# The order of sixteen query tiles in a causal attention pass: long and short tiles in turn

**Profile.** The page is one execution under the profiler, slowest core; times in us unless marked ns, Lnnn a source line. Parts: engine busy times, 40 slices in busy tenths (PEclk is TensorE's granted clock), DMA queues, the critical chain, the costliest instruction groups (busy, mean ns, idle before and its releaser), DMA issues. The chain is left out here.

```text
span 1588.7 us, 29416 instructions
## 1 busy us (share of the span) xinstructions
PE 1507.8 (95%) x11204; PEld 1214.3 (76%) x11204; DVE 950.2 (60%) x2639; ACT 797.1 (50%) x1112; POOL 450.6 (28%) x572
## 2 busy tenths in 40 slices
PE   6999999999999999999999789999999959999998
PEld 5788888877788888888888566777777737777776
DVE  4423212225677777777777489888888856544432
ACT  4334323334756656566556366656666643433320
POOL 2333233324244645645645200000000012322210
PEclk9999999999999999999999779999999979999999
DMA  8533443355411111111011422100000038865642
GB/s 303 215 127 113 159 159 133 112 193 191 154 35 61 35 41 61 34 41 61 35 41 35 148 85 81 54 27 15 14 15 15 21 122 284 271 195 190 216 156 68
DMA packets 83116, 171.49 MB, mean 108 GB/s; under 512 B 9378, under 2 KB 20386, under 8 KB 82978
## 3 DMA queue, kind: packets, MB, share of 16 engines
q1 hardware_dynamic: 82978, 169.63, 31.3%
HBM read 112.97 MB, written 56.62 MB: 107 GB/s over the span
## 5 line engine op out<-in xcount | busy, mean ns | idle before, releaser
L92 PE MATMUL h_banks<-h_w_hi,h_x_hi 128*128 128x512 f32 x1088 | 434.9, 400 | 22.5 <-DVE h_x_lo L676 14.3
L94 PE MATMUL h_banks<-h_w_hi,h_x_lo 128*128 128x512 f32 x1088 | 425.5, 391 | 0.0
L93 PE MATMUL h_banks<-h_w_lo,h_x_hi 128*128 128x512 f32 x1088 | 425.3, 391 | 0.0
L92 PEld LDWEIGHTS h_banks<-h_w_hi,h_x_hi 128*128 128x128 f32 x1088 | 205.5, 189 | 65.8 <-DVE h_x_lo L676 14.7
L94 PEld LDWEIGHTS h_banks<-h_w_hi,h_x_lo 128*128 128x128 f32 x1088 | 205.1, 188 | 43.5
L93 PEld LDWEIGHTS h_banks<-h_w_lo,h_x_hi 128*128 128x128 f32 x1088 | 205.6, 189 | 39.2
L145 POOL TENSOR_TENSOR h_stage_or_levels<-h_stage_or_levels,h_qk_or_hgrn 128x128 f32<-128x128 f32 x192 | 133.2, 694 | 234.4 <-ACT h_stage_or_levels L612 234.4
L1138 ACT ACTIVATE p_scores<-p_scores,p_nmx 128x256 f32<-128x256 f32 (+15 forms) x128 | 153.1, 1196 | 6.1 <-DVE p_nmx L1189 5.8
L1274 PE MATMUL p_ops<-p_V,p_WT 128*128 128x128 f32 x1088 | 147.1, 281 | 8.6 <-ACT p_WT L1147 8.4
L686 DVE TENSOR_REDUCE h_ss<-h_xs_sq_or_tok 128x8 f32<-128x512 f32 x34 | 21.7, 680 | 211.7 <-ACT h_xs_sq_or_tok L507 211.7
L1274 PEld LDWEIGHTS p_ops<-p_V,p_WT 128*128 128x128 f32 x1088 | 133.0, 193 | 15.7 <-ACT p_WT L1147 14.4
(11 more groups left out here) (220 smaller groups left out, 2605.8 us busy)
## 6 DMA issues: line engine op xcount, KB each, us to landing
h_stage_or_levels<-in_w_in SPq DMA_DIRECT2D x32, 512.0 KB, 6.1
h_xs_sq_or_tok<-in_xT SPq DMA_DIRECT2D x17, 512.0 KB, 5.9
h_qk_or_hgrn<-in_x SPq DMA_DIRECT2D x17, 512.0 KB, 6.0
tmp_xh_s<-h_x_hi SPq DMA_DIRECT2D x17, 512.0 KB, 3.6
tmp_xl_s<-h_x_lo SPq DMA_DIRECT2D x17, 512.0 KB, 4.8
h_x_hi<-tmp_xh_s SPq DMA_DIRECT2D x17, 512.0 KB, 3.7
h_x_lo<-tmp_xl_s SPq DMA_DIRECT2D x17, 512.0 KB, 4.6
f_xt<-in_x SPq DMA_DIRECT2D x16, 512.0 KB, 4.7
```

What stands on the lines that cost most here:

```text
L92: eng.matmul(out, x_hi[:, k, :], w_hi[:, k, :], start=(k == 0), stop=False)
L93: eng.matmul(out, x_hi[:, k, :], w_lo[:, k, :], start=False, stop=False)
L94: mm = eng.matmul(out, x_lo[:, k, :], w_hi[:, k, :], start=False, stop=(k == KD - 1))
```

**Old kernel.**

| what | value |
| --- | --- |
| median of three runs | 1596.12 us (1594.04 to 1598.6) |
| profiled execution, its own time | 1590.81 us |
| its span | 1588.7 us |
| TensorE busy in the span | 1507.8 us (95%) |
| VectorE, ScalarE, GpSimd busy | 950.2, 797.1, 450.6 us |
| 1140 to 1180 us: TensorE, VectorE, ScalarE busy | 39.83, 33.63, 27.07 of 40 us |
| 1220 to 1225 us: TensorE, VectorE, ScalarE busy | 5.00, 4.21, 3.66 of 5 us |
| 1280 to 1285 us: TensorE, VectorE, ScalarE busy | 3.79, 4.37, 3.20 of 5 us |

**Reference program.**

```python
def _diff_attend(q, k, v, q_pos, k_pos, lam):
    s = jnp.einsum('bqhmd,bshmd->bhmqs', q.astype(jnp.float32), k.astype(jnp.float32)) * (A_DQK ** -0.5)
    mask = k_pos[None, :] <= q_pos[:, None]
    s = jnp.where(mask, s, -jnp.inf)
    p = jax.nn.softmax(s, axis=-1)
    w = p[:, :, 0] - lam * p[:, :, 1]
    return jnp.einsum('bhqs,bshd->bqhd', w, v.astype(jnp.float32))

def _prompt_attend(q, k, v, pos, lam):
    B, T = q.shape[:2]
    nb = T // Q_BLOCK          # 16 tiles of 128 queries
    qb = q.reshape(B, nb, Q_BLOCK, A_HEADS, 2, A_DQK).swapaxes(0, 1)
    pb = pos.reshape(nb, Q_BLOCK)
    o = lax.map(lambda a: _diff_attend(a[0], k, v, a[1], pos, lam), (qb, pb))
    return o.swapaxes(0, 1).reshape(B, T, A_HEADS, A_DV)
```

**Patch.** The first eight tiles of the list (1, 3, ... 15) stay. The other eight came in falling order (14, 12, ... 0) and now come as 0, 14, 2, 12, 4, 10, 6, 8. The rule that spreads the preparation of new keys and queries over the steps gets a second case, for tiles with four or more new blocks; with this list no tile has more than three. SyncE may issue one load more ahead of each store.

```diff
-TILES = list(range(1, NP, 2)) + list(range(NP - 2, -1, -2))
+TILES = [1, 3, 5, 7, 9, 11, 13, 15, 0, 14, 2, 12, 4, 10, 6, 8]
...
         def prepared(n):
             u, h = divmod(n, H)
-            return tile_raw[u + 1][h - 1:h] if h and u + 1 < NP else ()
+            if u + 1 == NP:
+                return ()
+            r = tile_raw[u + 1]
+            return r[h - 1:h] if 0 < h and len(r) < H else r[len(r) * h // H:len(r) * (h + 1) // H] if len(r) >= H else ()
...
-                while at < len(raw) and at - 4 <= tile_raw[u][-1]:
+                while at < len(raw) and at - 5 <= tile_raw[u][-1]:
                     load(at)
                     at += 1
```

**Forecast.** The prediction took TensorE to bound the attention pass from tile 14 on. Minus 6 us of waits and drain, plus 11 of VectorE and 2 of ScalarE, made 7 us more: 1602 us, between 1593 and 1611.

**Outcome.** Slower: a run takes 0.73% more time than it did.

The kernel with the change takes 1606.24 us (median of four runs, 1603.89 to 1607.76) where the kernel before takes 1595.3 us: the ratio is 1.0073, 95% interval 1.0051 to 1.0095, slower by 10.9 us. The profiled execution took 1607.76 us, 16.9 us more than the profiled one of before; 2.6 us of that lie ahead of the first scores (909.27 us before, 911.84 us after), in work that the change doesn't touch.

What follows compares the result with a forecast made beforehand.

Steps and rivals of the forecast that it cites:

- The main cause: Tile 14's scores beside tile 0's values, three steps: TensorE about 3.9 us a step, VectorE 5.5, 5.5 and 7.4 us.
- the drain: End of the pass, on tile 8, whose values still cover most of the last latency: 1 us less.
- the three long tiles: TensorE's waits for free score buffers in tile 14 beside 0, about 4 us for 12 beside 2, 1 us for 10 beside 4.
- waits at the end that go: Short tiles at the end: most of TensorE's 8.4 us of waits for ScalarE's copies go, about 3 us stay.
- ScalarE's waits that come: Opposite steps, such as tile 0's scores beside tile 15's values: long exponentials ahead of the copies add perhaps 2 us.
- two chunks of score buffers: Tile 14's scores beside tile 0's values: buffering takes up some 2 us of TensorE's about 7 us of waits.
- the out rows: Tile 14's scores beside tile 0's values: out rows of the tile before add about 1 us.
- The gain at the end: Short tiles at the end and the drain on tile 8: minus 6 us of waits and drain together.

**Why the prediction was right on the side and too small in size.**

The forecast was 1602 us, from a sum of plus 7 us; measured were 1606.24 us, slower by 10.9 us. In the two profiled executions the half of the attention pass that the change reorders grew by 13.8 us, which the interval of the ratio (8 to 15 us) holds. The terms below are read from these traces; the 2.9 us between them and the timed runs stay open.

**The main cause was forecast and is shown.** Putting tile 14's scores beside tile 0's values (and, more weakly, 12 beside 2 and 10 beside 4) makes VectorE the slower engine for three steps. In tile 14's stretch, its four steps, VectorE is busy 27.30 of 29.74 us, while TensorE needs 21.90 us for its work there at the full clock. Taking 1.3 to 1.9 us of VectorE's work from each head of tiles 14, 12 and 10 shortened the reordered half by 5.6 us in the new order (up to 2.5 us of it because the clock stayed up), and the same cut left those tiles as long as they were (within 0.2 us) in the old one. A mixed order that never steps up by more than four tiles took 9.4 us less for that half than the new order.

**The sum, term by term.** TensorE's own need in the half is 183.5 us (its busy time in the run with VectorE's cut, same instructions on TensorE, clock at 1.00; the same work reads 184.5 us before, so this is good to about 1 us). Before, 191.6 us left it 8.1 us of waiting; after, 205.3 us leave 21.9 us, clock loss included. Of those, the stretches of tiles 14, 12 and 10 hold 7.8, 6.2 and 2.1 us, the short tiles 0, 2, 4 and 6 hold 4.3 us, the drain 1.5 us, tile 8 none. The forecast had 6, 4 and 1 us for the three long tiles: 11 us where 16.1 were measured, 13.5 of them at the full clock (6.5, 4.9 and 2.1 us) and 2.6 from the fall of the clock. For everything else (waits at the end that go, ScalarE's waits that come, the drain) it had 4 us less; measured were 2.3 us less (4.3 + 1.5 - 8.1). Together: plus 7 forecast, plus 13.8 in the trace.

**The term that was mis-sized: two chunks of score buffers would take up about 2 us in each long tile.** For the three steps of tile 14 beside tile 0's values the forecast took 18.4 us of VectorE's work less 11.7 us of TensorE's, added 1 us for the out rows and took off 2 us for the buffers, for 6 us of waits. In the trace VectorE is busy 18.43 of the 18.86 us of these steps, but TensorE's work in them is 13.18 us, in part because of 0.66 us of transposes for the next query block, so its waits are 5.7 us. With 13.2 in place of 11.7 us, the same working without buffers gives some 6.2 us: by this estimate the buffers took up about 0.5 us, not 2. That 6 us came so near to 5.7 us was luck, as the two errors cancel. No run changed the number of buffers. TensorE runs ahead by two chunks and then stands still until VectorE frees a buffer; and VectorE is still behind in the fourth step, which the forecast counted as free: at the full clock it takes 10.04 us, in which TensorE is busy 9.30 us.

**The step that was missing: the clock.** After waits for VectorE that leave TensorE busy 2.68 of 5 us, the granted clock falls to 1.2 GHz (0.58 of full over the next 5 us), and it is still low in the next step, with long scores and long values, which is TensorE-bound again. With 3.2 us of useless transposes put into the waits of the third steps of tiles 14 and 12, the clock stayed at 1.00 and the half became 2.5 us shorter. Not every wait brings it down: in tile 10's stretch, and in tile 14's with VectorE's cut, TensorE waited and the clock stayed at 1.00. The Trainium skill, "TensorE: Matmul & The Clock Gate", section "A second HAM failure mode: psum-queue depth-cycling", says that short idle times between matmul groups that cycle through PSUM can make the clock swing between its two levels. The trace agrees, with no wait in tile 14's stretch ahead of the fall longer than 1.18 us.

**The gain at the end was counted too high.** The prediction took 8.4 us of TensorE's waits for ScalarE's copies of the transposed weights as lying at the end and let 5 of them go. Only 5.8 us lay in the reordered half, and after the change there are 7.8 us of them there: the order takes them from the end and makes others, in steps where one chunk of scores stands before long values, and behind exponentials that wait for VectorE.

The Trainium skill, "Perfetto Trace Analysis", section "Optimization Strategy", says that interleaving regimes with different limits may help. Here the order did the opposite: in the falling order scores and values of like length already share each step, and the new order made two regimes that follow each other. The measurement decides.

**What to carry to other kernels.**

In a software pipeline that runs the front of one item beside the back of an earlier one, the cost of a step is the slower engine's time in that step, and a sum over all steps hides it; order the items so that neighbours are alike, and add up the maximum step by step, with the engine that falls behind carried over into the next step. Do not count on two chunks of buffers to even out an imbalance that lasts three steps: here they took up about 0.5 us of some 6, by estimate. Where TensorE has to wait now and then, look at the granted clock behind the waits: the next TensorE-bound step may pay for them a second time.

**What was not expected of the hardware.**

More work made a part of the kernel faster: 29 transposes of 0.11 us, thrown away, in TensorE's waits kept the clock at 1.00, and the reordered half took 202.80 us against 205.34 us with the change alone, in one trace of each. In the times of the whole kernel (ratios 1.0059 and 1.0073, with intervals that overlap) the difference is not shown.

The clock can fall in the falling order's tail as well. In one profiled execution with VectorE's cut, where nothing of tiles 2 and 0 was changed, tile 0's stretch, beside tile 2's values, ran at a granted clock of 0.58 and took 13.18 us, against 9.35 us at 1.00 in the profiled execution of the kernel before. That execution of before (1590.81 us) is also below the lowest of its timed runs (1594.04 us), which may be why the two profiles differ by more than the medians; this is argued and not shown.
